# A transformer layer: moving copies from VectorE to ScalarE and sizing interleaved projection pieces unequally

### What is the reference?

```python
h = rms_norm(x, pre_mix_g[l])
z = h @ w_in[l]
za, zb, zc = jnp.split(z, [NA_IN_COLS, NA_IN_COLS + RW_IN_COLS], axis=-1)
qa, ka, va = (split_heads(u, NA_HEADS) for u in jnp.split(za, 3, axis=-1))
ya = neighbourhood_attention(qa, ka, va, na_rpb[l])      # softmax over a bias and scaled scores
yb = rwkv7_mixer(zb, ...)      # a scan over tokens, both ways; then a norm of each head:
    # y = ((y - mu) * lax.rsqrt(var + LNX_EPS)).reshape(...) * lnx_g + lnx_b; y = (y + bonus) * g
yc = retention_mixer(*split(zc), ...)
y = jnp.concatenate([ya, yb, yc], axis=-1) @ w_out[l]
x = x + rms_norm(y, post_mix_g[l])
h = rms_norm(x, pre_mlp_g[l])
u = jnp.square(jax.nn.relu(h @ w_up[l])) @ w_down[l]
x = x + rms_norm(u, post_mlp_g[l])
```

### Which lines change?

Affine steps behind the recurrence's norm (`take_turned`) and copies of the transposed probabilities (`take_p`) go from VectorE to ScalarE. ScalarE's weight casts of an attention turn (in its `gap()`s) all come ahead of the exponentials (`weights`). On VectorE, `scale_q` comes behind `decayed`, and `rotate` ahead of `maxima`. The 352 depths of the turns are divided in the ratio of PIECES_OF_TURN instead of evenly, and the steps that make the next tile's keys and queries move to other gaps of the turn (`tilde` has 11 steps instead of 9 so that the engines' lists stay aligned).

```diff
+PIECES_OF_TURN = [4, 7, 3, 4] + [3, 5] + [4, 5] + [5, 5] + [5, 5] + [4, 3]
...
     done = spread(0, dense, DENSE_GAPS)
-    done += spread(dense, tail - dense, RW_CT * TURN_GAPS)
+    whole = [0] + list(itertools.accumulate(RW_CT * PIECES_OF_TURN))
+    done += [dense + (tail - dense) * x // whole[-1] for x in whole[:-1]]
...
                     if own_queries(t + 1):
-                        between = [(), (tl[1],), tl[2:5], tl[5:7], tl[7:9]]
+                        between = [(), (tl[1],), (tl[3],), (tl[6],), (tl[9],)]
+                        behind = [(), (tl[2], tl[4]), (tl[5],), (tl[7], tl[8]), (tl[10],)]
                     else:
-                        between = [(), (tl[1],), (tl[2],), (tl[5],), (tl[6],)]
-                        behind = [(), (), (), tl[3:5], tl[7:9]]
+                        between = [(), (tl[1],), (tl[3],), (tl[6],), (tl[7],)]
+                        behind = [(), (tl[2],), (), (tl[4], tl[5]), (tl[8], tl[9], tl[10])]
                     if t == 0:
                         square()
                     if t < RW_CT - 2:
-                        behind[3] = [feed(t + 2)[0]]
+                        behind[3] = (feed(t + 2)[0],) + tuple(behind[3])
...
# VectorE, tilde
-                return [nothing, lambda: sums(0), lambda: keys(0), nothing, nothing, lambda: sums(1), nothing, nothing,
-                        lambda: keys(1)]
+                return [nothing, lambda: sums(0), nothing, lambda: keys(0), nothing, nothing, lambda: sums(1), nothing, nothing,
+                        lambda: keys(1), nothing]
...
# VectorE, products
+                first_transposed(1)
                 take_bonus()
-                first_transposed(1)
...
# VectorE, behind the turns: take_turned is left out, and in the mix
             def turn(i):
                 attend, more = i < NA_T // 3, i < NA_T // 3 - 1
-                if more:
-                    scale_q(i + 1)
                 if attend:
                     for e in range(2):
                         scale_p(i, e)
...
                 decayed(i)
+                if more:
+                    scale_q(i + 1)
                 gap()
                 if attend:
-                    take_p(i, 0)
                     gap()
-                    take_p(i, 1)
                     gap()
-                    if more:
-                        maxima(i + 1)
+                if i < RET_CT - 1:
+                    rotate(i + 1)
+                if more:
+                    maxima(i + 1)
                 if i == 0:
                     summed_recurrence()
                     gated_recurrence()
-                if i < RET_CT - 1:
-                    rotate(i + 1)
...
# ScalarE, tilde
-                return [key_scales, lambda: decays(0), nothing, nothing, lambda: again(0), nothing, lambda: decays(1), nothing,
-                        lambda: again(1)]
+                return [key_scales, nothing, lambda: decays(0), nothing, nothing, lambda: again(0), nothing,
+                        lambda: decays(1), nothing, nothing, lambda: again(1)]
...
# ScalarE, behind the turns
+            def take_turned(t):
+                act.wait_ge(s["yt_done"], t // 2 + 1)
+                act.activation(y_rw[:, t], yt_bank[t // 2][:, (t % 2) * T:(t % 2 + 1) * T], ACT.Identity,
+                               bias=vect("lb")[:, t:t + 1], scale=vect("lg")[:, t:t + 1]).then_inc(s["yt_taken"], 1)
+
+            for t in range(RW_CT):
+                take_turned(t)
+
+            def take_p(i, e):
+                act.wait_ge(s["pt_done"], 2 * i + (e + 1))
+                if i:
+                    act.wait_ge(s["o_done"], i)
+                act.activation(pts[:, e], bank[4].rearrange("p (a b q) -> p a b q", a=2, b=2), ACT.Copy).then_inc(
+                    s["pt_ready"], 1)
...
                 if attend:
+                    take_p(i, 0)
+                    gap()
+                    take_p(i, 1)
                     gap()
                     gap()
                     if more:
                         weights(i + 1)
...
-                if i < RET_CT - 1:
+                if not attend and i < RET_CT - 1:
                     gap()
```

More of the change, by code:

```diff
@@ L1 @@
 from contextlib import ExitStack
+import itertools
 import math
@@ L500, in stage_a @@
             named = {"square": (square,), "root": (root,), "factor": (factor,), "lora": (lora,),
-                     "norm": (norm,), "sums_0": tl[0:2], "keys_0": tl[2:5], "sums_1": tl[5:7], "keys_1": tl[7:9]}
+                     "norm": (norm,), "sums_0": tl[0:3], "keys_0": tl[3:6], "sums_1": tl[6:8], "keys_1": tl[8:11]}
             for n in range(DENSE_GAPS):
@@ L810, in bonus_and_queries @@
                     queries(0)
-                return [first, nothing, nothing, bonus_and_queries, lambda: key_rate(1), nothing, nothing, lambda: queries(1),
-                        nothing]
+                return [first, nothing, nothing, nothing, bonus_and_queries, lambda: key_rate(1), nothing, nothing,
+                        lambda: queries(1), nothing, nothing]
             at = {"gap": 0, "scale": 0}
@@ L1336, in _ @@
             gap()
[L1337 to L1340, removed]
             def scale_q(i):
@@ L1353, in _ @@
             run(norm_steps(slice(RW_CT - 1, RW_CT), 2))
-            for t in range(RW_CT - 2):
-                take_turned(t)
             gap()
-            for t in range(RW_CT - 2, RW_CT):
-                take_turned(t)
             base = step[0]
@@ L1403, in scale_p @@
                                   ALU.mult).then_inc(s["p_scaled"], 1)
[L1405 to L1408, removed]
             def decayed(i):
@@ L2206, in tilde @@
             def tilde(t, p):
-                return [nothing] * 9
+                return [nothing] * 11
             def products(t, p, steps, early):
```

### What does the profiler show before the change?

How to read it: one execution, slowest core, us unless ns; L and a number is a source line. 1 busy time by engine, 2 the same in 40 slices (tenths; PEclk the granted TensorE clock), 3 DMA queues, 4 the chain that set the end, 5 groups by cost and what they waited for, 6 DMA issues and landing times.

```text
span 1306.1 us, 24358 instructions
## 1 busy us (share of the span) xinstructions
PE 1285.6 (98%) x9986; PEld 1103.3 (84%) x9986; DVE 829.9 (64%) x1162; ACT 641.9 (49%) x985; POOL 322.8 (25%) x266
## 2 busy tenths in 40 slices
PE   9999999999999999999999999999999999999997
PEld 7888888778889898888888888888888888888886
DVE  7778877877768977556555555555555555555564
ACT  6565555555434456456444444444444444444453
POOL 0223333233325220002444555555510000000000
PEclk9999999999999999999999999999999999999999
DMA  9766333342385447755766666666666666655672
GB/s 307 192 183 185 99 85 98 97 115 83 112 179 145 118 140 242 249 153 157 219 191 192 187 186 192 191 186 189 192 190 193 194 194 193 194 194 194 192 238 86
DMA packets 267695, 226.24 MB, mean 173 GB/s; under 512 B 15232, under 2 KB 240640, under 8 KB 266944
## 3 DMA queue, kind: packets, MB, share of 16 engines
q1 hardware_dynamic: 267344, 223.51, 57.6%
q0 software_dynamic: 240, 1.18, 0.3%
HBM read 222.56 MB, written 2.10 MB: 172 GB/s over the span
## 4 chain that ended last, share of the span: by engine, by line
PE 93%; DVE 3%; ACT 2%; issue 1%; DMA 0%; SPq 0%; DVEq 0%; ACTq 0%
PE psum L2509 33%; PE psum L2055 23%; PE psum L2066 12%; PE psum L2039 4%; PE psum L2045 3%; PE psum L2040 3%; PE psum L2119 2%; PE psum L2282 1%; PE psum L2126 1%; PE psum L2121 1%; PE psum L2297 1%; PE psum L2080 1%; PE psum L2217 1%; DVE w_lo L977 1%; PE psum L2084 1%
## 5 line engine op out<-in xcount | busy, mean ns | idle before, releaser
L977 DVE TENSOR_TENSOR w_lo<-raw,w_hi 128x1024 fp32r<-128x1024 f32 x393 | 500.6, 1275 | 367.2 <-ACT w_hi L1611 363.8
L1611 ACT ACTIVATE w_hi<-raw 128x1024 fp32r<-128x1024 f32 x393 | 417.1, 1065 | 443.5 <-PE psum L2509 195.7
L2509 PE MATMUL psum<-w_hi,act_both 128*128 128x512 f32 x1216 | 327.6, 389 | 0.9 <-DVE arena L1440 0.9
L2055 PE MATMUL psum<-act_both,w_hi 128*128 128x512 f32 x1296 | 315.4, 392 | 0.0
L2055 PEld LDWEIGHTS psum<-act_both,w_hi 128*128 128x128 f32 x1296 | 237.0, 188 | 45.3 <-issue 0.2
L2509 PEld LDWEIGHTS psum<-w_hi,act_both 128*128 128x128 f32 x1216 | 227.9, 188 | 49.2 <-DVE arena L1440 1.1
L2509 PE MATMUL psum<-w_lo,act_both 128*128 128x512 f32 x608 | 187.5, 389 | 0.0
L2066 PEld LDWEIGHTS psum<-act_both,w_lo 128*128 128x128 f32 x1296 | 169.4, 191 | 7.7
L2066 PE MATMUL psum<-act_both,w_lo 128*128 128x256 f32 x1296 | 173.3, 283 | 0.0
L2509 PEld LDWEIGHTS psum<-w_lo,act_both 128*128 128x128 f32 x608 | 114.1, 188 | 23.9
L922 POOL TENSOR_TENSOR arena<-arena 128x512 f32<-128x512 f32 x32 | 42.5, 1327 | 286.7 <-DVE arena L1552 286.7
(11 more groups left out here) (253 smaller groups left out, 1239.5 us busy)
## 6 DMA issues: line engine op xcount, KB each, us to landing
raw<-in_w_up SPq DMA_DIRECT2D x128, 512.0 KB, 4.0
raw<-in_w_down SPq DMA_DIRECT2D x128, 512.0 KB, 4.5
raw<-in_w_in SPq DMA_DIRECT2D x113, 512.0 KB, 4.2
raw<-in_w_out SPq DMA_DIRECT2D x32, 512.0 KB, 4.8
arena<-in_na_rpb SPq DMA_DIRECT2D x16, 128.0 KB, 5.2
arena<-in_x SPq DMA_DIRECT2D x2, 1024.0 KB, 7.7
arena<-in_x_t SPq DMA_DIRECT2D x3, 512.0 KB, 7.3
out_x<-arena SPq DMA_DIRECT2D x3, 512.0 KB, 2.7
```

What stands on the lines that cost most here:

```text
L977: dve.tensor_tensor(by_half(h, low(h)), by_pair(h, raw[:, place[h] % RAW]), by_half(h, high(h)).bitcast(F32), ALU.subtract).then_inc(s["lo ...
L1611: act.activation(by_half(h, high(h)), by_pair(h, raw[:, place[h] % RAW]), ACT.Copy).then_inc(s["hi_half"], 1)
L2055: last = pe.matmul(bank[b], w_hi[:, h % SPLIT, at:at + P], act_both[:, kt].rearrange("p a t -> p (a t)"), start=kt == 0, stop=stop and kt ...
L2509: last = pe.matmul(bank[4 * t + 2 * j + b], lhs[:, tokens], w[:, b * 512:(b + 1) * 512], start=start, stop=stop)
```

### How fast was the old version?

| | |
|---|---|
| median of 3 runs | 1308.24 us |
| profiled execution, its own time | 1307.86 us |
| its span in the trace | 1306.1 us |
| TensorE matmul busy | 1285.6 us (98%) |
| VectorE busy | 829.9 us (64%) |
| ScalarE busy | 641.9 us (49%) |
| GpSimd busy | 322.8 us (25%) |
| chain that ended last | PE 93%, DVE 3%, ACT 2%, issue 1% |

### Did it help?

Change in run time: +0.25%.

The changed kernel takes 1311.48 us (median of 9 runs, 1311.07 to 1312.15) against 1308.24 us before: 3.24 us slower, a ratio of 1.0025 with a 95% interval of 1.0017 to 1.0033. This lies outside the forecast range.

The account below looks back on a forecast made before the run. The prediction took TensorE to set the time almost everywhere, except from the recurrence's end through the first attention turn, where waits run through VectorE. 1308.2 - 2.0 (attention) - 0.7 (turns) = 1305.5 us, range 1302.3 to 1308.6 us.

Parts of the forecast that it names:

- In the turns there is little to win ... so they can only remove idle time: Recurrence's turns: unequal pieces can only remove TensorE idle time, 1.9 us in 97.70; 0.7 us gained over all turns.
- the gain at attention: End of recurrence through first attention turn: about 3.5 us off VectorE, 2.0 us gained of 2.9 us TensorE idle.
- the wait of 2.0 us that it named: First attention stretch: TensorE's largest wait for VectorE, 2.0 us at L2445, should mostly go.
- the later copies: After the first attention turn: copies moved off VectorE leave a stage that TensorE fills, so they are worth nothing.
- The sentence on the other side: Turns: smallest pieces cover 0.5 us less; a quarter of 24 x 0.5 us becomes waiting, attention gain fails: about 1311 us.

### Why was the prediction wrong?

**The main cause.** The unequal pieces made the recurrence's turns slower, by more than the operations moved to ScalarE gained at attention. With the sizes alone made equal again the kernel took 1306.69 us against 1307.93 us before the change on that chip; the full change took 1311.48 against 1308.24. Each against the kernel before on its own chip, the sizes thus cost 3.24 + 1.24 = 4.5 us, the rest of the change gains 1.2 us, and the sum is the 3.2 us that it is slower.

**The step that failed: "In the turns there is little to win ... so they can only remove idle time".** The prediction put 0.7 us of gain on the unequal pieces (the stretches of projection that TensorE does in the gaps), because TensorE showed hardly any idle time in the turns and the projection's sum stays. That bounds the gain and says nothing on the loss. In place of 0.7 us of gain the sizes cost 4.5 us: the even pieces had covered waits for other engines, and some of those that were cut no longer did. In the fourth and fifth turn TensorE's idle time went from 0.5 to 3.6 us. Two places make up most of the loss.

First, the third piece of a turn. It lies beside ScalarE's copies of v and of the transposed keys, about 2.5 us in a row, for which the next tile's low-rank product waits. In the fifth turn before the change TensorE (start us, us, operation) did two units of projection there, six passes of 512 columns:

```profile
299.63 0.50 PE L2119 MATMUL psum<-w_hi,act_both 128*128 128x512 f32 x1
...
300.90 0.39 PE L2126 MATMUL psum<-w_lo,act_both 128*128 128x512 f32 x1
301.22 1.13 PE L2199 MATMUL psum<-arena 64*128 64x256 f32 x8
```

After the change there is one unit, and a visible wait of 0.55 us; the second fence shows the first and the last of ScalarE's copies there:

```profile
301.99 0.50 PE L2125 MATMUL psum<-w_hi,act_both 128*128 128x512 f32 x1
...
302.56 0.39 PE L2132 MATMUL psum<-w_lo,act_both 128*128 128x512 f32 x1
303.50 0.70 PE L2205 MATMUL psum<-arena 64*128 64x256 f32 x4 [0.55 <-ACT arena_later L1767]
```

```profile
300.85 0.38 ACT L1762 ACTIVATE arena_later<-psum 64x256 f32<-64x256 f32 x1 [3.23 <-PE psum L2238]
...
302.30 1.06 ACT L1767 ACTIVATE arena_later<-psum 128x512 f32<-128x512 f32 x2
```

Over all turns this product waits 2.6 us for ScalarE instead of 0.6. With the turn's first four pieces equal and the other ten as changed, the wait was 0.4 us and the kernel took 1308.05 us, 3.4 us less than the full change; 1.5 us of that came in the first three turns and 2.0 in the fourth and fifth. That run evened out four pieces, so the third piece is named by the wait and not by a run of its own. The prediction counted 2.8 depths for such a piece; in the fifth turn, where depths go in pairs, it is 2. It priced the pieces by VectorE's latency, and here it is ScalarE that TensorE waits for.

Second, the end of the sixth turn. A weight half is made by a high cast on ScalarE (w_hi) and then a low cast on VectorE (w_lo). The sizes moved one half's low cast into the turn's last gap, ahead of the sums of the recurrence's norm. VectorE waited 2.23 us for ScalarE's high cast, which stood behind a copy that waited for TensorE; the sums and a copy for the scan came late, and the scan's first chunk took 9.50 us instead of 7.14. In the trace the chain of work that ended last runs through just these instructions, from ScalarE's copy at 373.95 us to the scan's product at 380.22 us. With the sixth turn's pieces equal and all else as changed, the kernel took 1309.16 us, 2.3 us less than the full change. The prediction had taken the sizes as moving projection only; they also move casts between gaps, and so their place in two engines' queues.

The Trainium skill's page "DVE: scalar operands, raw-bit mode, write accounting and state across instructions" (section "Flops that outlive an instruction") says: "The DVE's queue is one in-order queue". The trace agrees: VectorE's 0.29 us copy for the scan stood behind the stalled cast and the sums, and started 2.4 us after ScalarE's copy of the other half of the same product.

The gain that the prediction looked for was there, in a part of the turns: with the first four pieces of a turn equal and the other ten as changed, the first three turns took 119.4 us against 121.8 with all pieces equal. What it left out was larger.

**The step that held in part: the gain at attention.** The prediction counted 2.0 us there, from six affine steps and two copies taken off VectorE. With the moved operations and the new order in the mix alone the kernel took 1306.78 us against 1307.93, a gain of 1.15 us (ratio 0.999, 0.9981 to 0.9999). The direction was right, and the wait of 2.0 us that it named is gone. In the trace the stretch in question shortened by 3.1 us in the full change, more than counted. What failed is the term behind it: the later copies were priced at nothing, because TensorE was busy all through the rest of the mix, and that rest became 1.6 us longer, with 1.16 us of idle TensorE. In the run without the sizes it is the same: 57.00 us with 55.82 busy, where the kernel before took 55.00. TensorE waits there for low weight halves. VectorE at that place in the full change (start us, us, operation, idle before it):

```profile
447.89 1.22 DVE L981 TENSOR_TENSOR w_lo<-raw,w_hi 128x1024 fp32r<-128x1024 f32 x1 [2.06 <-ACT w_hi L1599]
```

And ScalarE there:

```profile
446.31 0.60 ACT L1852 ACTIVATE arena_later<-psum 128x512 f32<-128x512 f32 x1 [2.27 <-PE psum L2451]
446.81 1.05 ACT L1599 ACTIVATE w_hi<-raw 128x1024 fp32r<-128x1024 f32 x1
...
456.51 1.09 ACT L1599 ACTIVATE w_hi<-raw 128x1024 fp32r<-128x1024 f32 x1
```

And TensorE:

```profile
459.17 0.74 PE L2051 MATMUL psum<-act_both,w_lo 128*128 128x256 f32 x4 [0.91 <-DVE w_lo L981]
```

The moved copy L1852 waits 2.27 us for TensorE, and the high cast behind it in ScalarE's queue waits along; VectorE's low cast waits for the high one, the maxima and the exponentials follow late, and the next cast comes only at 456.51 us, with TensorE waiting 0.9 us for its low half. This chain is read from the trace and was not tried by itself, nor were the moved copies tried apart from the new order.

**The sentence on the other side.** The prediction's way to a slower time named a mechanism that took part, small pieces that no longer cover a latency, and gave about 1311 us with a chance of 0.10 for slower by over 0.2%. That this is near the measured 1311.48 us is luck. It let four pieces of a turn fall to 2.8 depths, where the list has three (the third, the fifth and the last), so its price for a quarter of the lost cover is 18 x 0.5 / 4 = 2.3 us and not 3; the sizes cost 4.5 us, about half of it by the order of the casts, which it does not have; and it took the gain at attention to fail, of which 1.2 us stayed.

**The places of the steps.** The next tile's keys and queries were made in other gaps. With these steps in their new places and the sizes equal the kernel took 1306.69 us, with them in the old places 1306.78: no difference that can be told.

### What carries over to other kernels?

Where a filler is spread between dependent steps and the engine that does it shows almost no idle time, the idle time bounds what a new division can gain, but not what it can lose: for each piece that shrinks, read the time from the step ahead of it to the release of the step behind it, on every engine that takes part, and compare that with the piece that is left. A division also sets where other queued work stands (here weight casts); list per gap what each engine will do, and look for an instruction that waits on another engine ahead of one that the critical engine needs. A copy moved to the less busy engine takes its wait along, and what stands behind it in that queue waits too (here 2.27 us ahead of a cast).

### What did the runs show of the hardware?

The copy of 128x512 out of PSUM took 0.686 us on VectorE before (median of eight, L1407) and 0.597 us on ScalarE after (L1852), 0.09 us less. The Trainium skill's page "Perfetto Trace Analysis" (section "Optimizing Scalar/DVE Operations") gives an access overhead on PSUM of about 125 ns for VectorE and 51 ns for ScalarE; an estimate from these figures alone is 0.07 us less on ScalarE, near what the copy's rows show. The affine steps, 128x256 out of PSUM, do not follow it: they took 0.534 us on VectorE (L1339) and 0.562 us on ScalarE (L1842), 0.03 us more.
